# All weight pieces of an expert as three float32r products

## The chip, the core and the metric

The program runs on one core of one Trainium2 chip. The metric is the device time of one execution in microseconds; the median of several runs counts. Engines are named as in the profile: PE is TensorE (matmul), PEld its weight loads, DVE is VectorE, ACT is ScalarE, POOL is GpSimd, SP is the engine that issues most of the DMAs. The clock of PE is given as a share of 2.4 GHz: 1.00 is the upper level and 0.50 the lower, 1.2 GHz.

## The reference, cut to what matters

Two layers of an encoder over two sequences of 512 tokens, each with a mixing part (three groups of attention heads) and an expert part. The change is in the expert part: each of 16 experts takes 64 tokens of each sequence and sends these 128 rows through three 1024 x 1024 weights, in float32.

```python
def expert_choice_ffn(hn, w_router, w_gate, w_up, w_down):
    ...
    aff = jax.nn.softmax(jnp.dot(hf, w_router).astype(jnp.float32), axis=-1)
    gate, idx = lax.top_k(aff.T, cap)
    xe = jnp.take(hf, idx, axis=0)
    hid = jax.nn.silu(jnp.einsum('ecd,edf->ecf', xe, w_gate)) * jnp.einsum('ecd,edf->ecf', xe, w_up)
    ye = jnp.einsum('ecf,efd->ecd', hid, w_down) * gate[..., None].astype(hn.dtype)
    y = jnp.zeros((n, d), hn.dtype).at[idx.reshape(-1)].add(ye.reshape(-1, d))
    ...
```

## The kernel before

**Slots and pieces.** The weights of an expert come through a ring of six slots of 2 MB each: gate, up, gate, up (halves of 512 columns) and two halves of down. An expert's work is cut into 24 pieces of two k-steps (256 rows of a weight by 512 columns). Pieces 0 to 3, 4 to 7, 8 to 11 and 12 to 15 use the four slots of gate and up (`gate_up`); pieces 16 to 23 use down (`down`). SP loads a slot for the next expert as soon as the slot's last piece is done.

**Split pieces.** 22 of the 24 pieces are multiplied in three float32r products per k-step. ACT rounds a piece of weights into one of ten `w_hi` buffers (`w_high`, L626); DVE subtracts that from the weights in place, which leaves the low part in the slot (`w_low`, L1025); PE then adds up high x high, high x low and low x high (L1416 to L1418 for gate and up, L1429 to L1431 for down). The tokens are split likewise: PE transposes the gathered rows (`turn_xe`, L1389), ACT scales and shifts them (`modulate`, L639) and rounds them (`x_hi`, L644, in the buffers merged_hi and x_hi1 by turns), DVE subtracts (`x_low`, L1034).

**Plain pieces.** Pieces 0 and 8 (`PLAIN`) are one float32 matmul per k-step (L1408) on the loaded slot and the unsplit tokens `hT`. The profile lists each of these matmuls as two instructions.

**Order.** Each engine runs an order written out by hand, and semaphores tie them together. PE: pieces 0 to 11; `turn_hid(q, 0)` (L1397), which transposes the first half of the hidden values; the first half of the next expert's tokens (`turn_xe`); pieces 12 to 15; the second half of the tokens; pieces 16 and 17; `turn_hid(q, 1)`; pieces 18 to 23. ACT: `silu(q, 0)` (L650), eight conversions, `silu(q, 1)`, `hidden_high` (L656), `modulate` of the next expert, four conversions, `hidden_high`, `modulate`, ten conversions for the next expert. DVE: two parts of `result` (L1056, the output of the expert before), a run of subtractions, `hidden(q, 0)` (L1042, the product silu x up, for which `turn_hid(q, 0)` waits), four subtractions, `hidden_low` (L1046), `x_low` of the next expert, two subtractions, `hidden(q, 1)`, two subtractions, `hidden_low`, `x_low`, eight subtractions for the next expert. POOL gathers the tokens of an expert by an indirect DMA (L408) and adds results to memory by another (L423).

**Counts.** `SPLIT` is the list of the 22 split pieces, and `LO` numbers them. A conversion into a `w_hi` buffer waits for the piece that used it ten conversions before. Of the next expert, the ten split pieces 1 to 7 and 9 to 11 are converted ahead.

Of the kernel before, what the change touches and what calls it, by code (L numbers as in the profile page):

```python
# [5 lines left out]
LAYERS, SEQS, SEQ, D = 2, 2, 512, 1024  # L6
HD = 64
P = 128
KT = D // P
# [3 lines left out]
EXPERTS, CAP = 16, 64  # L13
TOKENS = 2
PIECES, D_FIRST = 24, 16
PLAIN = (0, 8)
SPLIT = [n for n in range(PIECES) if n not in PLAIN]
HI = 10
RING = 6
GRID, NA_ROWS, NA_COLS, COL_OFF = 64, 8, 16, 31  # L20
TURNS = ADA // 512 // RING + SEQS + EXPERTS
# [63 lines left out]
def piece(n):  # L85

    if n < D_FIRST:
        return n // 4, 2 * (n % 4)
    n -= D_FIRST
    return 4 + n // 2 % 2, 4 * (n // 4) + 2 * (n % 2)  # L90


LAST_PIECE = [max(n for n in range(PIECES) if piece(n)[0] == slot) + 1 for slot in range(RING)]
LO = {n: at + 1 for at, n in enumerate(SPLIT)}


TURN_ORDER = (2, 0, 1)
# [25 lines left out]
def trunk(nc, x, c, w_ada, w_in, w_out, w_router, w_gate, w_up, w_down, g_final, consts, params, bias_rows, y):  # L123
# [3 lines left out]
    with ctx:  # L127
        def sb(name, shape, dt=f32):
            t = ctx.enter_context(nc.sbuf_tensor(name, shape, dt))
            place[name] = nc.sbuf_base - 4 * int(np.prod(shape[1:]))  # L130
            return t
# [5 lines left out]
        def sem(name):  # L137
# [7 lines left out]
        ring = [sb(f"ring{j}", [P, KT, 512]) for j in range(RING)]  # L145
# [23 lines left out]
        hT = [sb(f"hT{i}", [P, KT, P]) for i in range(2)]  # L169
# [35 lines left out]
        ring_r = [rounded(f"ring_r{j}", [P, KT, 512], place[f"ring{j}"]) for j in range(RING)]  # L205
# [3 lines left out]
        w_hi = [rounded(f"w_hi{n}", [P, 2, 512], at) for n, at in enumerate(spots)]  # L209
        x_hi = [merged_hi, rounded("x_hi1", [P, KT, P], place["bias_c"] + 8192)]  # L210
        x_lo = [[rounded(f"x_lo{n}0", [P, 4, P], first), rounded(f"x_lo{n}1", [P, 4, P], place[f"hT{n}"] + 2048)]
                for n, first in enumerate((place["h_lo_half"], place["bias_c"] + 12288))]
# [7 lines left out]
        slot_loaded = [sem(f"slot_loaded{j}") for j in range(RING)]  # L220
# [15 lines left out]
        piece_done, hi_ready, lo_ready = sem("piece_done"), sem("hi_ready"), sem("lo_ready")  # L236
        idx_ready = sem("idx_ready")
        xe_turned, xe_ready = sem("xe_turned"), sem("xe_ready")
        xe_hi_ready, xe_lo_ready = sem("xe_hi_ready"), sem("xe_lo_ready")
# [205 lines left out]
        def _(act):  # L445
# [171 lines left out]
            def w_high(q, n):  # L617

                j, kk = piece(n)
                at = len(SPLIT) * q + LO[n] - 1  # L620
                if n % 4 == 0 or n in (1, 9) or n == D_FIRST + 2:
                    act.wait_ge(slot_loaded[j], (q // EXPERTS * TURNS + q % EXPERTS + 2 + SEQS) * 16 + 16)
                if at >= HI:
                    before = at - HI
                    act.wait_ge(piece_done, PIECES * (before // len(SPLIT)) + SPLIT[before % len(SPLIT)] + 1)
                act.activation(w_hi[at % HI][:, :, :], ring[j][:, kk:kk + 2, :], ACT.Copy).then_inc(hi_ready, 1)  # L626

            def modulate(q, half):
# [30 lines left out]
            def experts(layer):  # L659
                modulate(layer * EXPERTS, 0)  # L660
                modulate(layer * EXPERTS, 1)
                for e in range(EXPERTS):
                    q = layer * EXPERTS + e
                    more = e + 1 < EXPERTS
                    silu(q, 0)
                    for n in range(12, 20):
                        w_high(q, n)
                    silu(q, 1)
                    hidden_high(q, 0)
                    if more:  # L670
                        modulate(q + 1, 0)
                    for n in range(20, 24):
                        w_high(q, n)
                    hidden_high(q, 1)
                    if more:
                        modulate(q + 1, 1)
                        for n in SPLIT[:10]:
                            w_high(q + 1, n)

            for layer in range(LAYERS):  # L680
                for s in range(SEQS):
                    attend(layer, s)
                act.wait_ge(logit_max, layer + 1)
                act.activation(probs_r, probs_r, ACT.Exp).then_inc(aff_exp, 1)
                spread_gate(2)
                for n in SPLIT[:10]:
                    w_high(layer * EXPERTS, n)
                experts(layer)

                act.wait_ge(x_there, layer + 1)  # L690
                for i in range(TILES):
                    act.dma_start(X[i][:, :], x_d[i * P:(i + 1) * P, :]).then_inc(x_in[i], 16)
# [11 lines left out]
        def _(dve):  # L704
# [315 lines left out]
            def w_low(q, n):  # L1020

                j, kk = piece(n)
                at = len(SPLIT) * q + LO[n] - 1
                dve.wait_ge(hi_ready, at + 1)
                dve.tensor_tensor(ring_r[j][:, kk:kk + 2, :], ring[j][:, kk:kk + 2, :], full(w_hi[at % HI][:, :, :]),  # L1025
                                  ALU.subtract).then_inc(lo_ready, 1)
# [32 lines left out]

            def experts(layer):  # L1060
                first = layer * EXPERTS
                for n in SPLIT[:2]:
                    w_low(first, n)
                x_low(first, 0)
                x_low(first, 1)
                for n in SPLIT[2:10]:
                    w_low(first, n)
                for e in range(EXPERTS):
                    q = first + e
                    more = e + 1 < EXPERTS  # L1070
                    for n in range(12, 16):
                        w_low(q, n)
                    hidden(q, 0)
                    for n in range(16, 20):
                        w_low(q, n)
                    hidden_low(q, 0)
                    if more:
                        x_low(q + 1, 0)
                    for n in range(20, 22):
                        w_low(q, n)  # L1080
                    hidden(q, 1)
                    for n in range(22, 24):
                        w_low(q, n)
                    hidden_low(q, 1)
                    if more:
                        x_low(q + 1, 1)
                        for n in SPLIT[:8]:
                            w_low(q + 1, n)
                    result(q)
                    if more:  # L1090
                        for n in SPLIT[8:10]:
                            w_low(q + 1, n)

            for layer in range(LAYERS):
# [18 lines left out]
        def _(pe):  # L1113
# [3 lines left out]
            for k in range(KT):  # L1117
                ins = pe.transpose(bank[0][:, SEQS * k:SEQS * (k + 1)], nat[0:2, k * P:(k + 1) * P], ident[0:2, 0:2])
# [281 lines left out]
            def gate_up(q, n):  # L1400

                j, kk = piece(n)
                out = bank[2 * (j % 2) + j // 2][:, :]
                if n in PLAIN:
                    pe.wait_ge(xe_ready, 2 * q + 1)
                    pe.wait_ge(slot_loaded[j], (q // EXPERTS * TURNS + q % EXPERTS + 2 + SEQS) * 16 + 16)
                    for k in (kk, kk + 1):
                        ins = pe.matmul(out, hT[q % 2][:, k, :], ring[j][:, k, :], start=(k == 0), stop=False)  # L1408
                else:
                    at = len(SPLIT) * q + LO[n] - 1  # L1410
                    pe.wait_ge(lo_ready, at + 1)
                    pe.wait_ge(xe_lo_ready, 2 * q + 2)
                    for k in (kk, kk + 1):
                        hi, lo = x_hi[q % 2][:, k, :], x_lo[q % 2][k // 4][:, k % 4, :]
                        high, low = w_hi[at % HI][:, k - kk, :], ring_r[j][:, k, :]
                        pe.matmul(out, hi, high, start=(k == 0), stop=False)  # L1416
                        pe.matmul(out, hi, low, start=False, stop=False)  # L1417
                        ins = pe.matmul(out, lo, high, start=False, stop=(k == KT - 1))  # L1418
                ins.then_inc(piece_done, 1)

            def down(q, n):

                j, kk = piece(n)
                at = len(SPLIT) * q + LO[n] - 1
                pe.wait_ge(lo_ready, at + 1)
                for k in (kk, kk + 1):
                    out = bank[2 + j][:, :]
                    high, low = w_hi[at % HI][:, k - kk, :], ring_r[j][:, k, :]
                    pe.matmul(out, hid_hi[:, k, :], high, start=(k == 0), stop=False)  # L1429
                    pe.matmul(out, hid_hi[:, k, :], low, start=False, stop=False)  # L1430
                    ins = pe.matmul(out, hid_lo[:, k, :], high, start=False, stop=(k == KT - 1))  # L1431
                ins.then_inc(piece_done, 1)
# [138 lines left out]
```

## Time and profile before

| | us |
|---|---|
| median of 3 runs | 2594.87 |
| lowest and highest run | 2592.47 and 2594.94 |
| span of the profiled execution | 2592.1 |
| PE busy in the span | 2350.5 |
| DVE busy in the span | 1701.4 |
| ACT busy in the span | 1432.5 |

The profiled execution's own device time is not listed apart from the runs; its span, from the first to the last instruction, is 0.4 us below the lowest run. The two expert stages run from about 714 to 1293 us and from about 1982 to 2559 us of the span. In a timeline, a row gives the start, the time, the engine, the source line, the operation with its tiles, and in brackets how long the engine was idle before it and for whom. A matmul's time includes its way through the array, so that rows of one stream overlap; the distance between their starts is what each one costs.

### The profile page before, as it was taken

The page shows a single profiled execution, that of the slowest core. Times are in us where ns is not written, and L with a number is a line of the kernel's source. Part 1 is how long each engine was busy: PE and PEld are TensorE (multiplying, and loading weights), DVE is VectorE, ACT ScalarE, POOL GpSimd, SP SyncE. Part 2 cuts the span into 40 slices and gives each one's busy share as a digit, 9 for nine tenths or more (in the row PEclk, how much of TensorE's full clock was granted, in tenths as well). Part 3 has the DMA queues.
Part 4 walks back from the last instruction along what each step waited for, and adds up shares of the span by engine and source line. Part 5 has one row for each costly group of instructions (what it writes and reads, how often), then busy time and mean ns, then how long its engine had stood idle before and what let it go on. Part 6 is the DMA issues. An engine that isn't in the chain of part 4 may idle for free.

```text
span 2592.1 us, 32292 instructions
## 1 busy us (share of the span) xinstructions
PE 2350.5 (91%) x11770; PEld 1685.5 (65%) x11770; DVE 1701.4 (66%) x2756; ACT 1432.5 (55%) x2589; POOL 436.1 (17%) x198
## 2 busy tenths in 40 slices
PE   5999889989499999999979988899985999999994
PEld 2556666666377777777736666565664777777773
DVE  1437645475478888888724565537646888888885
ACT  0326424354278788888613453325324888888883
POOL 0000000000012233322200000000000223333222
PEclk7799989999789999999979999899986999999997
DMA  9503112200479999999990300303006999999995
GB/s 404 225 1 131 50 58 85 117 31 17 171 277 383 378 378 387 381 389 379 365 414 25 130 26 35 132 1 130 26 25 244 365 379 376 389 378 390 377 369 194
DMA packets 54283, 583.88 MB, mean 225 GB/s; under 512 B 6094, under 2 KB 6094, under 8 KB 22864
## 3 DMA queue, kind: packets, MB, share of 16 engines
q1 hardware_dynamic: 36288, 514.87, 48.9%
q0 software_dynamic: 14384, 54.36, 7.0%
q10 hardware_dynamic: 3456, 12.58, 1.3%
q8 instruction: 97, 1.59, 0.2%
q14 instruction: 58, 0.48, 0.1%
HBM read 544.04 MB, written 39.85 MB: 225 GB/s over the span
## 4 chain that ended last, share of the span: by engine, by line
PE 80%; DVE 8%; DMA 7%; issue 2%; ACT 2%; POOL 0%; ACTq 0%; SPq 0%; POOLq 0%; DVEq 0%
PE bank L1416 8%; PE bank L1417 8%; PE bank L1418 8%; PE bank L1192 8%; PE bank L1429 5%; PE bank L1431 5%; PE bank L1430 5%; PE bank L1408 4%; DMA ring<-in_w_ada 4%; PE bank L1267 3%; PE bank L1284 3%; PE bank L1297 3%; PE bank L1329 3%; PE bank L1330 2%; PE bank L1331 2%
## 5 line engine op out<-in xcount | busy, mean ns | idle before, releaser
L1025 DVE TENSOR_TENSOR ring_r<-ring,w_hi 128x1024 fp32r<-128x1024 f32 x704 | 812.7, 1217 | 15.7 <-ACT w_hi L626 15.5
L626 ACT ACTIVATE w_hi<-ring 128x1024 fp32r<-128x1024 f32 x704 | 680.9, 1048 | 45.8 <-PE bank L1418 45.8
L1418 PE MATMUL bank<-w_hi,x_lo 128*128 128x512 f32 x896 | 352.4, 393 | 0.0
L565 ACT ACTIVATE pbuf<-pbuf,smin 128x256 f32<-128x256 f32 (+2 forms) x192 | 117.5, 612 | 260.4 <-DVE smin L848 252.9
L370 POOL TENSOR_TENSOR stat<-stat,neg_half 128x1 f32<-128x1 f32 (+2 forms) x88 | 68.4, 778 | 1045.7 <-DVE stat L928 513.2
L1192 PE MATMUL bank<-ring,hT 128*128 128x512 f32 x512 | 226.7, 599 | 0.0
L1429 PE MATMUL bank<-w_hi,hid_hi 128*128 128x512 f32 x512 | 207.9, 406 | 0.0
L1430 PE MATMUL bank<-ring_r,hid_hi 128*128 128x512 f32 x512 | 201.2, 393 | 0.0
L1431 PE MATMUL bank<-w_hi,hid_lo 128*128 128x512 f32 x512 | 200.4, 391 | 0.0
L1418 PEld LDWEIGHTS bank<-w_hi,x_lo 128*128 128x128 f32 x896 | 168.8, 188 | 39.6
L423 POOL DMA_INDIRECT residual<-nat,idx_t x16 | 120.0, 7499 | 436.9 <-DVE nat L1056 436.9
L1416 PE MATMUL bank<-w_hi,merged_hi 128*128 128x512 f32 x448 | 190.5, 425 | 1.4 <-DVE x_lo L1034 1.4
L1416 PE MATMUL bank<-w_hi,x_hi 128*128 128x512 f32 x448 | 190.7, 426 | 0.0
L1417 PE MATMUL bank<-ring_r,merged_hi 128*128 128x512 f32 x448 | 177.2, 396 | 0.0
L1417 PE MATMUL bank<-ring_r,x_hi 128*128 128x512 f32 x448 | 176.5, 394 | 0.0
L1192 PEld LDWEIGHTS bank<-ring,hT 128*128 128x128 f32 x512 | 97.1, 193 | 114.1 <-issue 113.9
L423 POOL DMA_INDIRECT residual<-xn,idx_t x16 | 107.4, 6713 | 375.8 <-DVE xn L1056 329.9
L639 ACT ACTIVATE hT<-bank,mods 128x64 f32<-128x64 f32 x512 | 158.2, 427 | 15.3 <-PE bank L1389 15.3
L1284 PEld LDWEIGHTS bank<-pbuf,V 128*64 128x64 f32 x1664 | 89.8, 137 | 89.3 <-issue 76.2
L1267 PE MATMUL bank<-kT,qT 64*128 64x512 f32 (+2 forms) x512 | 124.0, 561 | 25.1 <-ACT pbuf L565 25.0
L1297 PE MATMUL bank<-con,pbuf 128*128 128x128 f32 x832 | 137.0, 285 | 0.0
L1284 PE MATMUL bank<-pbuf,V 128*64 128x128 f32 x1664 | 120.2, 281 | 12.0 <-DVE pbuf L878 11.4
(206 smaller groups left out, 4148.4 us busy)
## 6 DMA issues: line engine op xcount, KB each, us to landing
ring<-in_w_gate SPq DMA_DIRECT2D x64, 2048.0 KB, 10.4
ring<-in_w_up SPq DMA_DIRECT2D x64, 2048.0 KB, 10.7
ring<-in_w_down SPq DMA_DIRECT2D x64, 2048.0 KB, 9.7
ring<-in_w_ada SPq DMA_DIRECT2D x24, 2048.0 KB, 23.5
ring<-in_w_in SPq DMA_DIRECT2D x16, 2048.0 KB, 24.4
ring<-in_w_out SPq DMA_DIRECT2D x8, 2048.0 KB, 10.8
residual<-X POOLq DMA_DIRECT2D x16, 512.0 KB, 3.0
normed<-xn POOLq DMA_DIRECT2D x16, 512.0 KB, 3.1
```

The source lines that it names most:

```text
L423: pool.indirect_dma_start(out=x_d[:, :], out_offset=bass.IndirectOffsetOnAxis(ap=idx_t[:, e:e + 1], axis=0), in_=xn[:, :] if e % 2 else na ...
L626: act.activation(w_hi[at % HI][:, :, :], ring[j][:, kk:kk + 2, :], ACT.Copy).then_inc(hi_ready, 1)
L1025: dve.tensor_tensor(ring_r[j][:, kk:kk + 2, :], ring[j][:, kk:kk + 2, :], full(w_hi[at % HI][:, :, :]), ALU.subtract).then_inc(lo_ready, 1)
L1192: ins = pe.matmul(out, tile_h[i][:, k, :], ring[ch][:, k, :], start=(k == 0), stop=(k == KT - 1))
L1284: ins = pe.matmul(bank[5 + qp // 4][g * HD:g * HD + HD, (qp % 4) * P:(qp % 4) * P + P], V[:, lo + b, vc:vc + HD], pbuf[:, 3 + v % 2, b * P ...
L1297: ins = pe.transpose(bank[3 + m % 2][:, b * P:(b + 1) * P], pbuf[:, m % 3, b * P:(b + 1) * P], ident)
L1416: pe.matmul(out, hi, high, start=(k == 0), stop=False)
L1417: pe.matmul(out, hi, low, start=False, stop=False)
L1418: ins = pe.matmul(out, lo, high, start=False, stop=(k == KT - 1))
L1429: pe.matmul(out, hid_hi[:, k, :], high, start=(k == 0), stop=False)
L1430: pe.matmul(out, hid_hi[:, k, :], low, start=False, stop=False)
L1431: ins = pe.matmul(out, hid_lo[:, k, :], high, start=False, stop=(k == KT - 1))
```

## The change

The two plain pieces become split pieces. `PLAIN`, `SPLIT` and `LO` go, and a piece's number in the run of conversions is now 24 for each expert and `n` within it. ACT and DVE so make 24 conversions and subtractions per expert in place of 22. The ten that are made ahead for the next expert are pieces 0 to 9; pieces 10 and 11 follow behind `silu(q, 0)` on ACT and behind `result` on DVE.

```diff
-PLAIN = (0, 8)
-SPLIT = [n for n in range(PIECES) if n not in PLAIN]
...
             def w_high(q, n):
...
-                at = len(SPLIT) * q + LO[n] - 1
-                if n % 4 == 0 or n in (1, 9) or n == D_FIRST + 2:
+                at = PIECES * q + n
+                if n % 4 == 0 or n == D_FIRST + 2:
                     act.wait_ge(slot_loaded[j], (q // EXPERTS * TURNS + q % EXPERTS + 2 + SEQS) * 16 + 16)
                 if at >= HI:
-                    before = at - HI
-                    act.wait_ge(piece_done, PIECES * (before // len(SPLIT)) + SPLIT[before % len(SPLIT)] + 1)
+                    act.wait_ge(piece_done, at - HI + 1)
...
                     silu(q, 0)
-                    for n in range(12, 20):
+                    for n in range(HI, 20):
                         w_high(q, n)
...
-                        for n in SPLIT[:10]:
+                        for n in range(HI):
                             w_high(q + 1, n)
...
-                    for n in range(12, 16):
+                    for n in range(HI, 16):
                         w_low(q, n)
                     hidden(q, 0)
...
                         x_low(q + 1, 1)
-                        for n in SPLIT[:8]:
+                        for n in range(8):
                             w_low(q + 1, n)
                     result(q)
                     if more:
-                        for n in SPLIT[8:10]:
+                        for n in range(8, HI):
                             w_low(q + 1, n)
...
-                if n in PLAIN:
-                    pe.wait_ge(xe_ready, 2 * q + 1)
-                    pe.wait_ge(slot_loaded[j], (q // EXPERTS * TURNS + q % EXPERTS + 2 + SEQS) * 16 + 16)
-                    for k in (kk, kk + 1):
-                        ins = pe.matmul(out, hT[q % 2][:, k, :], ring[j][:, k, :], start=(k == 0), stop=False)
-                else:
-                    at = len(SPLIT) * q + LO[n] - 1
-                    pe.wait_ge(lo_ready, at + 1)
-                    pe.wait_ge(xe_lo_ready, 2 * q + 2)
-                    for k in (kk, kk + 1):
-                        hi, lo = x_hi[q % 2][:, k, :], x_lo[q % 2][k // 4][:, k % 4, :]
-                        high, low = w_hi[at % HI][:, k - kk, :], ring_r[j][:, k, :]
-                        pe.matmul(out, hi, high, start=(k == 0), stop=False)
-                        pe.matmul(out, hi, low, start=False, stop=False)
-                        ins = pe.matmul(out, lo, high, start=False, stop=(k == KT - 1))
+                at = PIECES * q + n
+                pe.wait_ge(lo_ready, at + 1)
+                pe.wait_ge(xe_lo_ready, 2 * q + 2)
+                for k in (kk, kk + 1):
+                    hi, lo = x_hi[q % 2][:, k, :], x_lo[q % 2][k // 4][:, k % 4, :]
+                    high, low = w_hi[at % HI][:, k - kk, :], ring_r[j][:, k, :]
+                    pe.matmul(out, hi, high, start=(k == 0), stop=False)
+                    pe.matmul(out, hi, low, start=False, stop=False)
+                    ins = pe.matmul(out, lo, high, start=False, stop=(k == KT - 1))
                 ins.then_inc(piece_done, 1)
```

On DVE, this stands between the result of expert 6 of layer 0 and the product of expert 7 before the change (ring2 and ring3 are the slots of pieces 8 to 15, L1042 is `hidden`):

```order
L1056 SCALAR_TENSOR_TENSOR nat<-bank7,gate_t,gate 128x512
L1025 TENSOR_TENSOR ring_r2_60<-ring2,w_hi2_66 128x1024
L1025 TENSOR_TENSOR ring_r2_60<-ring2,w_hi3_67 128x1024
L1025 TENSOR_TENSOR ring_r3_61<-ring3,w_hi4_68 128x1024
L1025 TENSOR_TENSOR ring_r3_61<-ring3,w_hi5_69 128x1024
L1025 TENSOR_TENSOR ring_r3_61<-ring3,w_hi6_70 128x1024
L1025 TENSOR_TENSOR ring_r3_61<-ring3,w_hi7_71 128x1024
L1042 TENSOR_TENSOR pbuf<-pbuf,bank2 128x512
```

And this stands there after it:

```order
L1052 SCALAR_TENSOR_TENSOR nat<-bank7,gate_t,gate 128x512
L1021 TENSOR_TENSOR ring_r2_60<-ring2,w_hi6_70 128x1024
L1021 TENSOR_TENSOR ring_r2_60<-ring2,w_hi7_71 128x1024
L1021 TENSOR_TENSOR ring_r2_60<-ring2,w_hi8_72 128x1024
L1021 TENSOR_TENSOR ring_r2_60<-ring2,w_hi9_73 128x1024
L1021 TENSOR_TENSOR ring_r3_61<-ring3,w_hi0_64 128x1024
L1021 TENSOR_TENSOR ring_r3_61<-ring3,w_hi1_65 128x1024
L1021 TENSOR_TENSOR ring_r3_61<-ring3,w_hi2_66 128x1024
L1021 TENSOR_TENSOR ring_r3_61<-ring3,w_hi3_67 128x1024
L1038 TENSOR_TENSOR pbuf<-pbuf,bank2 128x512
```

The run between the two has two subtractions more, all four pieces of ring2 instead of two; the lines are four lower.

On PE, this is the end of expert 4 and the start of expert 5 of layer 0 before the change (ring0 is the slot of piece 0, hT1 the unsplit tokens):

```order
L1431 MATMUL bank7<-w_hi9_73,hid_lo_80 128x512
L1408 MATMUL bank0<-ring0,hT1 128x512 x2
L1416 MATMUL bank0<-w_hi0_64,x_hi1_74 128x512
L1417 MATMUL bank0<-ring_r0_58,x_hi1_74 128x512
L1418 MATMUL bank0<-w_hi0_64,x_lo10_77 128x512
```

And after it:

```order
L1421 MATMUL bank7<-w_hi9_73,hid_lo_80 128x512
L1406 MATMUL bank0<-w_hi0_64,x_hi1_74 128x512
L1407 MATMUL bank0<-ring_r0_58,x_hi1_74 128x512
L1408 MATMUL bank0<-w_hi0_64,x_lo10_77 128x512
L1406 MATMUL bank0<-w_hi0_64,x_hi1_74 128x512
L1407 MATMUL bank0<-ring_r0_58,x_hi1_74 128x512
L1408 MATMUL bank0<-w_hi0_64,x_lo10_77 128x512
```

Two plain matmuls, one for each k-step of piece 0, have become six.

## Rows read from the trace of the kernel before

**Rows 1.** The page: span, and busy time of each engine, with share and instructions.
```profile
span 2592.1 us, 32292 instructions
...
PE 2350.5 (91%) x11770; PEld 1685.5 (65%) x11770; DVE 1701.4 (66%) x2756; ACT 1432.5 (55%) x2589; POOL 436.1 (17%) x198
```

**Rows 2.** Windows: stretch, its length, busy time by engine, PE clock, DMA share, GB/s.
```profile
760.00:1250.00 490.00, 490.00 (x2145) 383.00 (x2144) 417.44 (x414) 399.39 (x600) 159.71 (x27) 1.00 0.98 383
```

**Rows 3.** Timeline of PE around expert 9 of layer 0 (L1397 is `turn_hid`).
```profile
1043.86 1.88 PE L1408 MATMUL bank<-ring,hT 128*128 128x512 f32 x4
...
1045.80 0.39 PE L1417 MATMUL bank<-ring_r,x_hi 128*128 128x512 f32 x1
...
1046.72 0.39 PE L1418 MATMUL bank<-w_hi,x_lo 128*128 128x512 f32 x1
...
1055.05 0.39 PE L1418 MATMUL bank<-w_hi,x_lo 128*128 128x512 f32 x1
...
1061.17 0.60 PE L1397 MATMUL bank<-con,pbuf 128*128 128x128 f32 x4
...
1079.58 1.88 PE L1408 MATMUL bank<-ring,hT 128*128 128x512 f32 x4
```

**Rows 4.** Timeline of DVE, and of POOL (last row), in the same expert.
```profile
1039.38 0.69 DVE L1034 TENSOR_TENSOR x_lo<-hT,x_hi 128x512 fp32r<-128x512 f32 x1 [2.33 <-ACT x_hi L644]
...
1050.74 6.89 DVE L1025 TENSOR_TENSOR ring_r<-ring,w_hi 128x1024 fp32r<-128x1024 f32 x6
1057.55 0.68 DVE L1042 TENSOR_TENSOR pbuf<-pbuf,bank 128x512 f32<-128x512 f32 x1
...
1065.51 0.69 DVE L1034 TENSOR_TENSOR x_lo<-hT,merged_hi 128x512 fp32r<-128x512 f32 x1 [2.14 <-ACT merged_hi L644]
...
1072.07 0.69 DVE L1046 TENSOR_TENSOR hid_lo<-bank,hid_hi 128x512 fp32r<-128x512 f32 x1 [0.38 <-ACT hid_hi L656]
...
1051.60 7.51 POOL L423 DMA_INDIRECT residual<-nat,idx_t  x1 [23.70 <-DVE nat L1056]
```

**Rows 5.** Timeline of ACT in the same expert.
```profile
1050.42 6.73 ACT L626 ACTIVATE w_hi<-ring 128x1024 fp32r<-128x1024 f32 x7
1058.59 1.06 ACT L626 ACTIVATE w_hi<-ring 128x1024 fp32r<-128x1024 f32 x1 [1.44 <-PE bank L1418]
1061.36 0.60 ACT L650 ACTIVATE pbuf<-bank 128x512 f32<-128x512 f32 x1 [1.71 <-PE bank L1418]
...
1064.84 0.63 ACT L644 ACTIVATE merged_hi<-hT 128x512 fp32r<-128x512 f32 x1
```

**Rows 6.** Timeline where PE waited for DVE at full clock (output projection, layer 1).
```profile
1938.49 0.69 DVE L953 TENSOR_TENSOR xn<-bank,gate 128x512 f32<-128x512 f32 x1 [6.21 <-PE bank L1331]
...
1939.24 0.50 PE L1329 MATMUL bank<-ring_r,merged_hi 128*128 128x512 f32 x1 [0.78 <-DVE xn L953]
1939.58 0.39 PE L1330 MATMUL bank<-ring_r,merged_hi 128*128 128x512 f32 x1
```

**Rows 7.** Windows of 1 us ahead of the loads of w_down (columns as Rows 2).
```profile
1004.00:1005.00 1.00, 1.00 (x6) 0.82 (x5) 0.74 (x2) 1.00 (x2) 0.00 (x0) 1.00 1.08 463
1005.00:1006.00 1.00, 1.00 (x6) 0.83 (x5) 1.00 (x2) 1.00 (x2) 0.00 (x0) 1.00 0.28 115
```

**Rows 8.** The load at L306 that starts near 1044: issue, and time to landing.
```profile
L306 SPq DMA_DIRECT2D ring<-in_w_down x1: 328/328/328, 1044.0 to 1044.0; - x1
...
DMA to landing us min/median/max: 9.8/9.8/9.8
```

**Rows 9.** Windows of slow PE clock: layer starts and output projection (columns as Rows 2).
```profile
1985.46:1989.92 4.46, 3.75 (x4) 1.18 (x5) 1.53 (x3) 4.41 (x11) 0.00 (x0) 0.56 0.39 118
...
721.55:726.38 4.83, 4.83 (x12) 3.81 (x12) 4.83 (x5) 0.43 (x1) 0.00 (x0) 0.50 0.00 0
...
1930.81:1934.79 3.98, 3.98 (x10) 3.14 (x10) 0.69 (x1) 0.63 (x1) 0.00 (x0) 0.51 0.00 0
```

**Rows 10.** The subtraction by its tile: count, shortest, median and longest in ns.
```profile
L1025 DVE TENSOR_TENSOR ring_r<-ring,w_hi x704: 1207/1217/1227, 708.1 to 2549.7; 128x1024 fp32r<-128x1024 f32 x176
```

More of the change, by code:

```diff
@@ L93 @@
 LAST_PIECE = [max(n for n in range(PIECES) if piece(n)[0] == slot) + 1 for slot in range(RING)]
-LO = {n: at + 1 for at, n in enumerate(SPLIT)}
 TURN_ORDER = (2, 0, 1)
@@ L685, in _ @@
                 spread_gate(2)
-                for n in SPLIT[:10]:
+                for n in range(HI):
                     w_high(layer * EXPERTS, n)
@@ L1061, in experts @@
                 first = layer * EXPERTS
-                for n in SPLIT[:2]:
+                for n in range(2):
                     w_low(first, n)
@@ L1065, in experts @@
                 x_low(first, 1)
-                for n in SPLIT[2:10]:
+                for n in range(2, HI):
                     w_low(first, n)
@@ L1403, in gate_up @@
                 out = bank[2 * (j % 2) + j // 2][:, :]
-                if n in PLAIN:
-                    pe.wait_ge(xe_ready, 2 * q + 1)
-                    pe.wait_ge(slot_loaded[j], (q // EXPERTS * TURNS + q % EXPERTS + 2 + SEQS) * 16 + 16)
-                    for k in (kk, kk + 1):
-                        ins = pe.matmul(out, hT[q % 2][:, k, :], ring[j][:, k, :], start=(k == 0), stop=False)
-                else:
-                    at = len(SPLIT) * q + LO[n] - 1
-                    pe.wait_ge(lo_ready, at + 1)
-                    pe.wait_ge(xe_lo_ready, 2 * q + 2)
-                    for k in (kk, kk + 1):
-                        hi, lo = x_hi[q % 2][:, k, :], x_lo[q % 2][k // 4][:, k % 4, :]
-                        high, low = w_hi[at % HI][:, k - kk, :], ring_r[j][:, k, :]
-                        pe.matmul(out, hi, high, start=(k == 0), stop=False)
-                        pe.matmul(out, hi, low, start=False, stop=False)
-                        ins = pe.matmul(out, lo, high, start=False, stop=(k == KT - 1))
+                at = PIECES * q + n
+                pe.wait_ge(lo_ready, at + 1)
[6 more added lines that the diff above has]
+                    ins = pe.matmul(out, lo, high, start=False, stop=(k == KT - 1))
                 ins.then_inc(piece_done, 1)
@@ L1423, in down @@
                 j, kk = piece(n)
-                at = len(SPLIT) * q + LO[n] - 1
+                at = PIECES * q + n
                 pe.wait_ge(lo_ready, at + 1)
```

## Prediction

> **What bounds the kernel now.** I read first the busy table and then the windows over the two expert stages, because the change touches nothing else. On the page TensorE (PE) is busy for 91% of the span [rows 1]; in the 490 us from expert 1 into expert 14 of layer 0 it is busy for all 490, at a granted clock of 1.00, while VectorE has 417, ScalarE 399 and the DMA engines a share of 0.98 [rows 2]. So inside the stage TensorE never waits, and what one expert costs TensorE is what it costs the kernel. The timeline gives the period: piece 0 of expert 9 starts at 1043.86 and that of expert 10 at 1079.58 [rows 3], **35.72 us**. Next I read the two helpers in the same period, because they get the added work. VectorE's longest gaps are at the two `x_lo` steps, 2.33 and 2.14 us; at the last `hid_lo` it has one of 0.38 [rows 4]. ScalarE waits 1.44 us for a free `w_hi` buffer and 1.71 us for piece 11 [rows 5]. TensorE, VectorE and the memory stream are all near full, so a gain on one must be carried round the loop through the others.
>
> **What the change takes from TensorE.** A plain piece is two k-steps, each one float32 matmul; a split piece is six float32r matmuls. Between the last matmul of piece 1 at 1046.72 and that of piece 7 at 1055.05 lie 36 matmuls, 8.33 us [rows 3], or 0.2314 us each and 1.388 a piece. From the start of the plain piece 0 to the second matmul of piece 1 it takes 1045.80 - 1043.86 = 1.94 us; in a stream of split pieces this is seven matmuls, 1.62. A piece so saves 0.32 us, an expert with two of them **0.64**, and TensorE alone would go down to 35.08 us a period.
>
> **What it adds on ScalarE: nothing late.** Two conversions per expert, but all ten that are made ahead are now pieces 0 to 9 (before: 1 to 7 and 9 to 11), so pieces 10 and 11 move behind the first `silu`. There ScalarE has 1.44 us of waiting ahead of its conversion at 1058.59 and 1.71 us ahead of the next `silu` at 1061.36 [rows 5], 3.15 in all. Two conversions cost 1.92 (seven of them took 6.73 from 1050.42, so 0.96 each [rows 5]), and piece 11 ends 0.64 earlier; 3.15 - 1.92 - 0.64 = 0.6 us stay, with the first `silu` also 0.32 earlier, 0.9. Its wait for a free buffer is gone with that: the conversion of piece 19 needs piece 9 done, which is earlier than the point that ScalarE now reaches it.
>
> **What it adds on VectorE: a tie.** Two subtractions per expert. Eight before the two `result` steps stay eight; the run behind them grows from six to eight. Six took 1050.74 to 1057.55 [rows 4], 6.81 us or 1.135 each, so the product step (`hidden`) behind them starts 2.27 us later, at 1059.82, and ends 0.68 later at 1060.50 instead of 1058.23. The transposes of `turn_hid` wait for it. TensorE starts them at 1061.17 now [rows 3]; with two cheaper pieces ahead it would be there at 1061.17 - 0.64 = **1060.53**. A slack of 2.94 us shrinks to 0.03. TensorE starts a matmul 0.06 us after the VectorE result that it waits for (end 1939.18, start 1939.24), and the first one after a wait then holds it 0.1 longer (0.34 to the next, against 0.23) [rows 6]. So TensorE is late by 0 (the release falls just in time) to 0.24 us (late by 0.13, and 0.11 for the refill). I take **0.12**, since 1060.50 + 0.06 is almost on the point.
>
> Does VectorE come round again, or does it fall behind with each expert? I take the start of `turn_hid` as zero, with `hidden` begun at -0.78. Four subtractions follow from -0.19 to 4.36, `hid_lo` takes 0.61, and at 4.97 it comes to `x_lo`. ScalarE's `x_hi` is done at 1064.84 + 0.63 - 1061.17 = 4.30 [rows 5], so the 2.14 us of waiting are gone: they pay for the added work. Then 0.61, two subtractions (2.28), the second product (0.60) and two more (2.27) lead to 10.73. The last `hid_lo` can't start before 1072.07 - 1061.17 = 10.90, as now [rows 4]. So VectorE is back in step by 0.17 us, and what follows (the second `turn_hid` to the eight subtractions) is as before. The period becomes 35.08 + 0.12 = **35.20**, with ends of 35.08 and 35.32.
>
> **The memory stream** gets 0.5 us less per period. In the old period there is a dip before the loads of w_down start: 463 GB/s in one microsecond, 115 in the next [rows 7]. The w_down half that is loaded last lands 9.8 us after 1044.0 [rows 8], at 1053.8, and ScalarE converts its first piece as the seventh behind 1050.42, near 1056.2 [rows 5]; two conversions more ahead of it add 1.9 to this 2.4 us. I cost it at nothing; without that cover a late load would hold ScalarE by as much as it is late.
>
> **The first expert of each layer loses cover.** There the plain piece 0 ran while the second half of the token tile was still being split: it needs only the unsplit tile. Now TensorE waits for that split. In layer 0 the next piece starts at 721.55 and the clock stays at half (0.50, or 1.2 GHz) up to 726.38 [rows 9]. Piece 0 now starts there, so the rest is one piece later: 1.39 us, down to 0.97 if the clock rises as soon as in the stretch of 3.98 us from 1930.81 (0.51) [rows 9]; I take 1.3. In layer 1 the clock rose inside the plain piece's own stretch (0.56 on average up to 1989.92, where the next piece begins) [rows 9]. With that piece gone the split stream starts cold: 1.39 plus half of a cold stretch of 3.98 to 4.83 us, so 3.4 to 3.8; I take 3.6. Piece 8 gives 0.32 back in both. Net **+4.3** (3.7 to 4.6).
>
> **The sum.** 15 more experts in each of 2 layers, 30 x (0.64 - 0.12) = 15.6 gained, 4.3 lost: **-11.3 us**. Behind a layer's last expert the loads of w_ada are released by its last pieces, so the gain is carried on. With the ends, 30 x 0.64 - 3.7 = 15.5 and 30 x 0.40 - 4.6 = 7.4. The profiled span is 2592.1 [rows 1], 2.8 below the median of the runs (2594.87); its own run time is not listed. 2592.1 - 11.3 = 2580.8 of span, and with the same 2.8 around it **2583.6**.
>
> **Rivals.**
> - *VectorE late by more.* If the chain around it is 0.3 to 0.65 us longer than I sum (a slack of 0.03 hides no error), the period is 35.35 to 35.75: 30 x 0.37 - 4.3 to a loss of 5, 2588 to 2600. For it: three limits within 0.2 us. Against: subtractions are even, 1207 to 1227 ns over all 704 [rows 10]. The Trainium skill (SBUF — State Buffer, "Who interferes with whom") says that a VectorE instruction with two SBUF inputs contends with GpSimd reads of SBUF, which would stretch the added ones; the 1.135 us above are of six that lie under the 7.51 us of GpSimd's scatter [rows 4], and no run here shows a stretch.
> - *The memory stream sets the pace.* At a share of 0.98 [rows 2] the loads may give no more than the 0.02 that is idle: half of it, 0.3 us a period, would leave 30 x 0.3 - 4.3 = 4.7, so 2590. Against: the dip [rows 7] and the 2.4 us of reserve.
> - *Slower: the clock.* TensorE, now without a gap, would meet a short wait in every period. If it took the clock down once a period for as long as the 3.98 us at half rate [rows 9], this costs 2.0 us, more than the 0.64 gained: 30 x (2.0 - 0.52) + 4.3 = 49, so 2644. It decides as soon as the clock falls in over a fifth of the periods (0.2 x 30 x 2.0 = 12, the whole gain). Against: at 1939.24 TensorE had been idle for 0.78 us, six times the wait, and its first matmul then took 0.34 us to the next [rows 6]; at half clock even one in a stream takes 0.40 (12 in the 4.83 us from 721.55 [rows 9]). The Trainium skill (TensorE: Matmul & The Clock Gate, "A second HAM failure mode: psum-queue depth-cycling") tells of a kernel whose many short pauses between groups of matmuls made the clock swing between both levels. That speaks against this change; by it the result would be this rival's, and the row of a single pause does not settle many.
> - *Not what it says*: that float32r gives less in these two pieces than elsewhere. They use the same lines and shapes as the 22 others, so I give it no time of its own.
>
> **How the numbers follow.** Forecast (2579 to 2588): 0.70. VectorE late by more: 0.17. Memory: 0.08. Clock: 0.05. A change of 0.2%, 5.2 us, is about what a measurement of this kernel can tell: faster is below 2589.7. All of the forecast and a third of the next two cases make 0.77 faster; 0.16 stay within, 0.07 slower (the clock, and the far end of VectorE). The range takes the forecast's ends, 2.4 us below for the scatter of the runs (2592.47 to 2594.94), and above reaches into the two middle cases: 2577 to 2591.
>
> **What the profile after would show.** Right: a period of 35.1 to 35.3; a small TensorE wait, released by VectorE's product step, at the first `turn_hid` of each expert and nowhere else; VectorE's wait at the first `x_lo` of each period gone, the one at the second still 2.3; ScalarE without a wait for `w_hi` buffers; a first split piece at half clock in layer 1. Wrong: waits of ScalarE for loads (memory), stretches of clock below 1.00 within the stage (clock), or a product step that ends over 0.3 us behind the last matmul of piece 11.

## The result and the profile after

| | before | after |
|---|---|---|
| median, us | 2594.87 (5 runs, 2592.15 to 2595.23) | 2576.13 (5 runs, 2574.36 to 2580.12) |
| span of the profiled execution | 2592.1 | 2572.6 |

The ratio of after to before is 0.9935, with a 95% interval of 0.9924 to 0.9946: faster by 18.7 us by the medians, by 14 to 20 by the interval. A second measurement in another session (run e2 below) gave 0.9931, 0.9919 to 0.9942. The forecast was 2583.6 with a range of 2577 to 2591, and its sum was 11.3 us gained. The forecast is right in kind, and the gain is larger than its sum: the median after, 2576.13, lies 0.9 us below the range and below the 2579 to 2588 of the forecast's main case. By the ratio, 0.9935 x 2594.87 = 2578.0, the time is just inside the range.

The page of after, to be set beside [rows 1]:

```profile
span 2572.6 us, 32676 instructions
...
PE 2323.6 (90%) x11898; PEld 1702.1 (66%) x11898; DVE 1769.0 (69%) x2820; ACT 1492.3 (58%) x2653; POOL 503.5 (20%) x198
```

DVE has 64 instructions and 68 us more, ACT 64 and 60 more; PE has 27 us less. The windows of after, the first row beside [rows 2], the other two from the first split matmul of a layer's experts to the last `result`:

```profile
760.00:1250.00 490.00, 490.00 (x2230) 397.76 (x2229) 451.58 (x446) 433.17 (x642) 191.55 (x27) 1.00 0.98 387
...
719.34:1283.61 564.27, 564.23 (x2552) 457.67 (x2552) 514.90 (x507) 482.83 (x709) 201.31 (x28) 1.00 0.96 377
1975.38:2539.77 564.39, 564.34 (x2552) 457.68 (x2552) 514.95 (x508) 482.82 (x709) 201.26 (x29) 1.00 0.93 362
```

PE is still full and at a clock of 1.00. The same two stretches of before, by the same view:

```profile
721.55:1293.37 571.82, 571.78 (x2484) 446.66 (x2484) 481.35 (x475) 453.03 (x677) 167.20 (x28) 1.00 0.96 372
...
1989.92:2559.44 569.52, 569.48 (x2484) 444.85 (x2484) 481.28 (x476) 453.06 (x677) 167.14 (x29) 1.00 0.93 359
```

So the two stages are 7.55 and 5.13 us shorter, 12.7 together. The spans differ by 19.5: the other 6.8 lie where the change does nothing. The stretch between the stages, 1293.37 to 1989.92 before, was 696.55 us and is now 691.77. That is the first thing that the runs had to sort out.

The period, beside [rows 3] (L1406 starts piece 0, L1393 is `turn_hid`):

```profile
1038.01 0.39 PE L1406 MATMUL bank<-w_hi,x_hi 128*128 128x512 f32 x1
...
1054.71 0.42 PEld L1393 LDWEIGHTS bank<-con,pbuf 128*128 128x128 f32 x4 [0.32 <-DVE pbuf L1038]
1054.72 0.66 PE L1393 MATMUL bank<-con,pbuf 128*128 128x128 f32 x4
...
1073.19 0.39 PE L1406 MATMUL bank<-w_hi,merged_hi 128*128 128x512 f32 x1
```

From piece 0 to piece 0 it is 35.18 us. The weight load of `turn_hid` now waits for the product step on DVE. DVE and ACT in the same expert, beside [rows 4] and [rows 5]:

```profile
1044.90 9.16 DVE L1021 TENSOR_TENSOR ring_r<-ring,w_hi 128x1024 fp32r<-128x1024 f32 x8
1053.98 0.68 DVE L1038 TENSOR_TENSOR pbuf<-pbuf,bank 128x512 f32<-128x512 f32 x1
...
1059.73 0.68 DVE L1030 TENSOR_TENSOR x_lo<-hT,merged_hi 128x512 fp32r<-128x512 f32 x1
```

```profile
1044.27 9.60 ACT L622 ACTIVATE w_hi<-ring 128x1024 fp32r<-128x1024 f32 x10
1054.86 0.60 ACT L646 ACTIVATE pbuf<-bank 128x512 f32<-128x512 f32 x1 [0.99 <-PE bank L1408]
```

Eight subtractions instead of six run ahead of the product, which ends at 1054.66, and PE starts the transposes 0.06 later. The 2.14 us that DVE waited at its first `x_lo` are gone, and ACT converts ten pieces in a row and has 0.99 us left. The table of waits over 760 to 1250 us shows the one new wait of PE, in all 14 experts there, under the two waits of DVE for the second half of the tokens that are left:

```profile
DVE x_lo L1030 <- ACT x_hi L640: 16.4, 7, 2.3
DVE x_lo L1030 <- ACT merged_hi L640: 16.4, 7, 2.3
PEld bank L1393 <- DVE pbuf L1038: 4.6, 14, 0.4
```

### The profile page after: what moved, and what is told of

The parts are those of the page before. It is cut to its first block, busy times and chain, and to the rows that moved or that the text cites. A ratio compares the mean times of both kernels' runs of the same rounds, so it can differ in the third digit from the quotient of the medians.

```text
span 2572.6 us, 32676 instructions
## 1 busy us (share of the span) xinstructions
PE 2323.6 (90%) x11898; PEld 1702.1 (66%) x11898; DVE 1769.0 (69%) x2820; ACT 1492.3 (58%) x2653; POOL 503.5 (20%) x198
## 4 chain that ended last, share of the span: by engine, by line
PE 80%; DVE 8%; DMA 7%; issue 3%; ACT 2%; POOL 1%; ACTq 0%; SPq 0%; POOLq 0%; DVEq 0%
PE bank L1406 9%; PE bank L1407 9%; PE bank L1408 9%; PE bank L1188 8%; PE bank L1419 5%; PE bank L1421 5%; PE bank L1420 5%; DMA ring<-in_w_ada 4%; PE bank L1263 3%; PE bank L1280 3%; PE bank L1293 3%; PE bank L1325 3%; PE bank L1326 2%; PE bank L1327 2%; PE bank L1184 2%
## 5 line engine op out<-in xcount | busy, mean ns | idle before, releaser
L1021 DVE TENSOR_TENSOR ring_r<-ring,w_hi 128x1024 fp32r<-128x1024 f32 x768 | 885.5, 1218 | 9.4 <-ACT w_hi L622 9.4
L622 ACT ACTIVATE w_hi<-ring 128x1024 fp32r<-128x1024 f32 x768 | 738.0, 1047 | 0.0
L1408 PE MATMUL bank<-w_hi,x_lo 128*128 128x512 f32 x1024 | 403.5, 394 | 0.0
L420 POOL DMA_INDIRECT residual<-nat,idx_t x16 | 156.3, 9770 | 401.6 <-DVE nat L1052 401.6
L1408 PEld LDWEIGHTS bank<-w_hi,x_lo 128*128 128x128 f32 x1024 | 193.2, 189 | 45.1
L1406 PE MATMUL bank<-w_hi,merged_hi 128*128 128x512 f32 x512 | 204.4, 399 | 12.4 <-DVE x_lo L1030 12.4
L420 POOL DMA_INDIRECT residual<-xn,idx_t x16 | 139.2, 8701 | 330.3 <-DVE xn L1052 290.1
L1407 PE MATMUL bank<-ring_r,merged_hi 128*128 128x512 f32 x512 | 202.9, 396 | 0.0
L1406 PE MATMUL bank<-w_hi,x_hi 128*128 128x512 f32 x512 | 202.6, 396 | 0.0
L1407 PE MATMUL bank<-ring_r,x_hi 128*128 128x512 f32 x512 | 201.4, 393 | 0.0
## 6 DMA issues: line engine op xcount, KB each, us to landing
ring<-in_w_gate SPq DMA_DIRECT2D x64, 2048.0 KB, 10.2
```

Source lines behind the costliest of these rows:

```text
L420: pool.indirect_dma_start(out=x_d[:, :], out_offset=bass.IndirectOffsetOnAxis(ap=idx_t[:, e:e + 1], axis=0), in_=xn[:, :] if e % 2 else na ...
```

## The experiments

### e1 and e2: both kernels once more

No edit. The question is whether the 6.8 us outside the expert stages belong to the change.

> The kernel before, unchanged, for a second profile of it. Theory A (of the 19.5 us between the two spans, 12.7 lie in the expert stages, and the other 7 are chance: clock steps that fall elsewhere in the mixing parts): the expert stages repeat within 0.5 us (571.8 and 569.5), while the mixing part of layer 1 comes out several us from the 643.4 of the first profile. Rival B (the change itself also shortens what lies outside the expert stages): mixing in layer 1 stays near 643 here and near 638 in the kernel after.

> The kernel after, unchanged, for a second profile. Both theories: expert stages 564.3 and 564.4, period 35.18. A: mixing in layer 1 anywhere between 637 and 644 us, median nearer to 2594.9 - 12.7 = 2582 than to 2576. B: mixing near 638 again, median 2575 to 2577.

Measured: before again 2592.42 us (12 runs, 2588.04 to 2596.20), after again 2576.00 (6 runs, 2572.05 to 2580.11). The windows of the two stages, first of e1, then of e2:

```profile
722.60:1294.15 571.55, 571.51 (x2484) 446.48 (x2484) 481.35 (x476) 453.19 (x677) 167.23 (x28) 1.00 0.96 372
1989.41:2560.68 571.27, 571.23 (x2484) 446.22 (x2484) 481.37 (x475) 453.21 (x677) 167.18 (x29) 1.00 0.92 358
```

```profile
722.26:1286.11 563.85, 563.81 (x2552) 457.34 (x2552) 514.89 (x507) 482.82 (x709) 201.33 (x28) 1.00 0.96 377
1981.62:2545.59 563.97, 563.93 (x2552) 457.40 (x2552) 514.91 (x508) 482.81 (x709) 201.24 (x29) 1.00 0.93 362
```

In this pair the stages are 7.70 and 7.30 us shorter, **15.0** together, and the spans (2593.4 and 2578.3) differ by 15.1: nothing is left outside. The stretch between the stages took 695.26 and 695.51. So the 6.8 us of the first pair need not come with the change. By the spans and windows, all that lies outside the stages took 1450.8 and 1450.6 us in the two profiles of before, 1443.9 and 1450.5 in the two of after: the same kernel differs from itself by as much. In this theory A holds for that pair, but three of its numbers fell. Stage 2 of before did not repeat within 0.5 us, the stretch between the stages of before moved by 1.3 us and not by several, and e2's median came out at 2576 again, where A gave nearer 2582. Over all 43 timed runs of the kernel before (mean 2593.1) and the 11 of after (2576.5) the difference is 16.6, so 1.6 us more than the stages show. Single runs of one kernel spread over 8 to 10 us; by that spread the 95% interval of the 16.6 is about 14.7 to 18.5, so the remainder is not clear of noise, and I leave it open.

Layer 1 of before is 1.75 us longer here than in the first profile. The timeline of e1 shows why:

```profile
1989.41 0.77 PE L1416 MATMUL bank<-w_hi,merged_hi 128*128 128x512 f32 x1 [0.71 <-DVE x_lo L1034]
1989.98 0.63 PE L1417 MATMUL bank<-ring_r,merged_hi 128*128 128x512 f32 x1
1990.41 0.63 PE L1418 MATMUL bank<-w_hi,x_lo 128*128 128x512 f32 x1
```

A matmul takes 0.43 us, half rate. In the first profile the clock had risen before this point (0.56 on average ahead of it [rows 9]); here, behind the same plain piece, it had not. The kernel before had that warm start by chance of the execution.

### e3 and e4: one of the two pieces alone

```diff
-PLAIN = (0, 8)
+PLAIN = (0,)        # e3; e4: PLAIN = (8,)
...
-                    for n in range(12, 20):
+                    for n in range(11, 20):
...
-                    for n in range(12, 16):
+                    for n in range(11, 16):
```

> Only piece 8 is split, piece 0 stays plain. If a split piece is worth 0.32 us to TensorE and VectorE's slack of 2.94 us before the first transposes of the hidden values only shrinks to 1.5, the period is 35.74 - 0.32 = 35.42 with no wait of TensorE, the first experts keep their cover, and both stages together gain 32 x 0.32 = 10.2 us. Rival (the gain comes from something else than the price of a piece, for instance from fewer clashes of the two kinds of matmul): not half of the change's 0.56 a period.

> Only piece 0 is split, piece 8 stays plain. Period 35.42 as with piece 8 alone, 30 x 0.32 = 9.6 gained, but the first expert of each layer has lost the work that it had while the tokens were split: about 1.3 us lost in layer 0 and 3.6 in layer 1, so the two stages gain 4.7 together, some 5 less than with piece 8 alone. Rival (that cover is worth nothing): the same gain as with piece 8 alone.

Measured: e3 2581.58 us (5 runs, ratio 0.9955, 0.9942 to 0.9968), e4 2583.24 (5 runs, 0.9957, 0.9944 to 0.997). The windows of the stages, e3, then e4:

```profile
719.04:1285.45 566.41, 566.37 (x2516) 452.59 (x2516) 499.35 (x492) 468.29 (x693) 184.26 (x28) 1.00 0.96 376
1979.83:2545.64 565.81, 565.77 (x2516) 452.12 (x2516) 499.37 (x491) 468.29 (x693) 184.20 (x29) 1.00 0.93 361
```

```profile
720.73:1288.40 567.67, 567.63 (x2520) 452.81 (x2520) 499.44 (x492) 468.49 (x693) 184.26 (x28) 1.00 0.96 375
1984.38:2551.78 567.40, 567.36 (x2520) 452.55 (x2520) 499.42 (x491) 468.46 (x693) 184.21 (x29) 1.00 0.93 360
```

The period of e3 is 1073.68 - 1038.26 = 35.42, as expected; PE has no wait for DVE in it:

```profile
1038.26 1.88 PE L1408 MATMUL bank<-ring,hT 128*128 128x512 f32 x4
...
1073.68 1.88 PE L1408 MATMUL bank<-ring,hT 128*128 128x512 f32 x4
```

Against e1 the stages are 10.6 us shorter in e3 (10.2 expected) and 7.75 in e4 (4.7 expected). The price of a piece holds; the loss of cover is real but smaller: 2.85 us between the two kernels by one profile of each, where I had expected some 5. The timed runs alone don't separate e3 from e4, since their intervals overlap.

### e5 and e6: is VectorE the last to arrive?

```diff
+                    dve.tensor_tensor(pbuf[:, 4, :], con[:, 0:512], con[:, 512:1024], ALU.add)
                     hidden(q, 0)
```

> The kernel before, with one more VectorE instruction per expert right ahead of the product step (a sum of constants into scratch memory, about 0.6 us; the outputs stay as they are). Theory A (before the change VectorE had 2.9 us to spare there): period unchanged at 35.74. Rival (VectorE already set the pace somewhere else): period up by 0.6.

> The kernel after, with the same added VectorE instruction of about 0.6 us. Theory A (after the change the product step of VectorE is the last to arrive at the first transposes of the hidden values): the whole 0.6 comes through, period 35.18 + 0.6 = 35.8, TensorE's wait there 0.7, the stages 18 us longer together. Rival (TensorE alone sets the period and its small wait there is only the way in which the trace draws it): period at most 0.1 longer.

Measured, one run each: 2591.27 and 2596.46 us. The argument here rests on the periods, which repeat within 0.1 us from expert to expert, and not on these two times. In e5 the period is 1077.45 - 1041.72 = 35.73, the old one, though DVE has 0.6 us more to do:

```profile
1041.72 1.88 PE L1409 MATMUL bank<-ring,hT 128*128 128x512 f32 x4
...
1077.45 1.88 PE L1409 MATMUL bank<-ring,hT 128*128 128x512 f32 x4
```

In e6 it is 1081.08 - 1045.30 = 35.78, longer by the whole 0.60, and PE now shows the wait itself, 0.49 us where 0.7 was expected; the last row is the window of its first stage, 9.0 us longer than after, with PE idle for 7.5 us in it:

```profile
1045.30 0.39 PE L1407 MATMUL bank<-w_hi,x_hi 128*128 128x512 f32 x1
...
1062.61 0.66 PE L1394 MATMUL bank<-con,pbuf 128*128 128x128 f32 x4 [0.49 <-DVE pbuf L1038]
...
1081.08 0.39 PE L1407 MATMUL bank<-w_hi,merged_hi 128*128 128x512 f32 x1
```

```profile
721.87:1295.11 573.24, 565.75 (x2552) 457.75 (x2552) 524.53 (x523) 483.53 (x709) 210.35 (x28) 1.00 0.95 371
```

The same instruction is free before the change and costs its full length after it. That is the tie: after the change, DVE's product step ends just as PE reaches the first transposes, and whatever comes on top on DVE is added to the period. The last window also answers the rival on the clock: with a pause of half a microsecond in every expert the granted clock of the stage is still 1.00.

### e7: the product step earlier

```diff
-                    for n in range(HI, 16):
+                    for n in range(HI, 12):
                         w_low(q, n)
                     hidden(q, 0)
-                    for n in range(16, 20):
+                    for n in range(12, 20):
                         w_low(q, n)
```

> The kernel after, with the product step four subtractions earlier in VectorE's order (behind pieces 10 and 11, ahead of 12 to 15). Theory A: TensorE's wait at the first transposes is gone, period 35.08, the two stages 3 us shorter together than after (564.2 to about 562.7 each). Rival (some other limit sits just behind, the memory stream for one): period stays at 35.15 to 35.2.

Measured: 2573.22 us (5 runs, 2572.46 to 2574.70), 0.9922 of before (0.9908 to 0.9935). Its timeline of PE:

```profile
1036.94 0.39 PE L1406 MATMUL bank<-w_hi,x_hi 128*128 128x512 f32 x1
...
1053.59 0.60 PE L1393 MATMUL bank<-con,pbuf 128*128 128x128 f32 x4
...
1072.01 0.39 PE L1406 MATMUL bank<-w_hi,merged_hi 128*128 128x512 f32 x1
```

The wait is gone and the period is 35.07 us. The windows of its stages:

```profile
719.46:1281.71 562.25, 562.22 (x2552) 458.66 (x2552) 514.66 (x507) 481.88 (x709) 192.23 (x28) 1.00 0.96 378
1975.49:2537.77 562.28, 562.25 (x2552) 458.63 (x2552) 514.66 (x507) 481.87 (x709) 192.16 (x29) 1.00 0.93 364
```

Together they are 3.3 us less than in e2. This is what TensorE's own price allows: neither the memory stream nor ScalarE stands right behind.

### e9: and the cover kept

The edit of e7, and piece 0 of the first expert of each layer stays plain (the list of split pieces then leaves out two of 768):

```diff
+PLAIN = [layer * EXPERTS * PIECES for layer in range(LAYERS)]
+SPLIT = [m for m in range(LAYERS * EXPERTS * PIECES) if m not in PLAIN]
+AT = {m: at for at, m in enumerate(SPLIT)}
...
-                at = PIECES * q + n
+                if PIECES * q + n in PLAIN:
+                    return
+                at = AT[PIECES * q + n]
...
+                if PIECES * q + n in PLAIN:
+                    pe.wait_ge(xe_ready, 2 * q + 1)
...
+                        ins = pe.matmul(out, hT[q % 2][:, k, :], ring[j][:, k, :], start=(k == 0), stop=False)
```

> As e7, and piece 0 of the first expert of each layer is plain again, so that TensorE has work while the second half of the tokens is split. Theory A: each stage loses the price of the missing cover, six matmuls or 1.39 us, so 561.3 each; more in a run in which the plain piece brings the clock up before the split stream starts. The two stages are 15.0 + 3 + 2.8 = 20.8 us shorter than in the kernel before; time near 2572. Rival (the cover is worth nothing): as e7.

Measured: **2571.18 us** (5 runs, 2570.51 to 2573.85), 0.9916 of before (0.9902 to 0.993), the fastest of all. The windows of its stages:

```profile
720.28:1281.05 560.77, 560.74 (x2546) 457.38 (x2546) 514.59 (x507) 481.92 (x709) 192.22 (x28) 1.00 0.97 379
1975.43:2536.58 561.15, 561.11 (x2546) 457.74 (x2546) 514.59 (x508) 481.82 (x709) 192.19 (x29) 1.00 0.93 364
```

1.5 and 1.1 us less than e7 in the two layers, against 1.39 worked out for each, and 20.9 us less together than in e1, against 20.8. The cover is worth about one piece per layer. By the medians e9 is 2.0 us below e7, and by the ratios their intervals overlap, so that step is shown by the windows, not by the times.

## Why the prediction was right, and where its sizes were off

*TensorE's saving.* Right. I had 0.64 us an expert from the distance to the second split matmul. e7, in which nothing else holds PE, shows 35.738 (mean of 28 periods of before) - 35.064 = 0.67. I had read a single period of 35.72, and periods of before lie between 35.71 and 35.78.

*VectorE's tie.* Right, and to the size: PE arrives, the product ends, and both are within a tenth of a microsecond. I took a loss of 0.12 us per expert; after and e7 differ by 0.12 (mean periods of 35.182 and 35.064). That it came out to the hundredth is luck, since I took the middle of 0 to 0.24. That the waiting at the first `x_lo` pays for the added subtractions is seen in the row at 1059.73, which has no wait. e5 and e6 settle that this is a bound and not how the trace draws a wait.

*ScalarE and the memory stream at nothing.* Right: 0.99 us left at the second `silu` where I had 0.9, no wait for a `w_hi` buffer, no wait for a load in the table of waits, and e7 lets the memory stream run faster still.

*The first expert.* The mechanism was right; the size of the term, 4.3 us in the sum, fits one pair of profiles and not the other. 30 periods give 30 x 0.556 = 16.7 us. In the first pair the stages gain 12.7, so the first experts cost 4.0 in all; in e1 and e2 they gain 15.0, so they cost 1.7. Both layers of after start cold, as I had said:

```profile
719.34:723.75 4.41, 4.41 (x11) 3.45 (x12) 4.41 (x5) 0.43 (x1) 0.00 (x0) 0.50 0.00 0
1975.38:1979.79 4.41, 4.41 (x11) 3.48 (x12) 4.41 (x5) 0.43 (x1) 0.00 (x0) 0.50 0.00 0
```

The difference lies in the kernel before. I priced layer 1 at 3.6 us because [rows 9] showed the clock rising there behind the plain piece. That was one execution; e1 shows the same kernel starting cold in layer 1, and so the change gave up a warm start that the kernel had only sometimes. Five of the profiled executions begin layer 1 with the plain piece: before and e5 came out of it at full clock, e1, e3 and e9 at half. The rows are of e5, then of e3, with starts 0.24 and 0.42 us apart:

```profile
1987.66 0.40 PE L1418 MATMUL bank<-ring_r,merged_hi 128*128 128x512 f32 x1
1987.90 0.40 PE L1419 MATMUL bank<-w_hi,x_lo 128*128 128x512 f32 x1
```

```profile
1980.40 0.63 PE L1417 MATMUL bank<-ring_r,merged_hi 128*128 128x512 f32 x1
1980.82 0.63 PE L1418 MATMUL bank<-w_hi,x_lo 128*128 128x512 f32 x1
```

Where before also starts cold, the loss per layer is the 1.39 us of a piece that is no longer done in the gap, less the 0.32 of piece 8: 2.1 in both layers by this sum, 1.7 by the windows.

*The rest.* With 16.7 for the periods in place of 15.6 and 1.7 for the first experts in place of 4.3, the sum goes from 11.3 to 15.0. The timed difference is 16.6 (means) to 18.7 (medians of the first session). The 1.6 to 3.7 us beyond the stages have no cause that a run shows. In the first pair of profiles 6.8 us lie outside the stages, between them and ahead of the first; in the second pair nothing does.

*The rivals.* The clock: behind the cold start of a layer the granted clock of after is 1.00 (the 490 us from 760 to 1250, above), with a pause in each expert of 0.1 us, and the stage of e6 has 1.00 with a pause of 0.5. The half rate that I set against this rival was read a little short: 0.40 us a matmul by division, 0.43 by the starts in e1. The rule of the Trainium skill (TensorE: Matmul & The Clock Gate, "A second HAM failure mode: psum-queue depth-cycling") tells of a kernel with many short pauses whose clock swings; this kernel, with one pause in 35 us, doesn't. VectorE late by more: no; the subtractions of after took 1205 to 1228 ns, as before [rows 10].

## What to carry to other kernels

When the engines around the bounding one are nearly full too, price a change by going round the loop once: what the one engine saves, where the next one stops having slack, and whether a wait further on gives that back. A wait that vanishes elsewhere can pay for added work, and a test that adds a known cost at the suspected place in both kernels tells a bound from a gap in the drawing. Don't price a clock step from one execution: here two of five executions came out of the plain piece warm, so take the cold and the warm case as two cases with chances.

## What the runs showed of the hardware

**GpSimd pays for VectorE's subtractions.** The prediction weighed a stretch of VectorE's instructions beside the scatter, and the runs show none. The stretch is on the other side: POOL is busy for 503.5 us instead of 436.1. The scatter of a result is issued as a run of subtractions goes by, and takes 7.50 us with six of them (before), 8.64 with seven (e3 and e4), 9.77 with eight (after) and 5.23 with four (e7): 1.135 us for each, the time of one subtraction. The last scatter of a layer, with no such run beside it, takes 1.55. First the timelines of POOL in after (a scatter inside the stage and layer 0's last) and in e7, then DVE's product step in e7:

```profile
1045.76 9.78 POOL L420 DMA_INDIRECT residual<-nat,idx_t  x1 [20.87 <-DVE nat L1052]
...
1285.11 1.55 POOL L420 DMA_INDIRECT residual<-xn,idx_t  x1 [18.48 <-DVE xn L1052]
```

```profile
1044.69 5.24 POOL L420 DMA_INDIRECT residual<-nat,idx_t  x1 [20.77 <-DVE nat L1052]
1050.23 8.75 POOL L405 DMA_INDIRECT X<-normed,idx_t  x1 [0.30 <-issue]
```

```profile
1048.37 0.68 DVE L1038 TENSOR_TENSOR pbuf<-pbuf,bank 128x512 f32<-128x512 f32 x1
```

In both kernels the scatter ends 1.56 us after the product step starts (1055.54 against 1053.98, 1049.93 against 1048.37), the first instruction after the run that has an input in PSUM instead of two in SBUF. In e7, where eight subtractions follow the product, it is the next gather that is held: 8.75 us instead of 4.21 with four. That the hold is not the subtractions' own is seen in e6: the sum of constants, which also reads two inputs in SBUF and adds 0.60 us to the run, lengthens the scatter by the same 0.60 (in e5 to 8.11 from 7.50):

```profile
1053.05 10.38 POOL L420 DMA_INDIRECT residual<-nat,idx_t  x1 [20.88 <-DVE nat L1052]
```

The Trainium skill (SBUF — State Buffer, "Who interferes with whom") says that a VectorE instruction with two SBUF inputs contends with a GpSimd instruction that reads SBUF. The rows agree with that; they add that VectorE's back-to-back run keeps its pace and GpSimd stands until the run ends. No run here varied which of them starts first. Inside the stages it costs nothing here, since no engine waits for the scatter in the table of waits. What it would cost where tokens are gathered just in time, no run here shows.
